# Four chunks of the second output projection's weights split inside the attention, and the two meetings around the turn of y removed

## The edit

In the attention, after the steps g = 21, 23, 25 and 28, ScalarE and VectorE each split one of the chunks 0 to 3 of the second projection's weights; `oproj_act` and `oproj_dve` then split chunks 4 to 7 only. The four early chunks go to `wf` (new names for memory that is dead by then) and `wo`; the others to the upper half of `wh_m`, `wl_m` and to `wo`. The last two meetings go. In their place TensorE waits for the last addition to `yat` before it turns, and for the low parts of tiles 0 and 1 (`o_low`) before the projection's first product, of tiles 2 and 3 before their products. The first chunks of the MLP, split ahead into `wh_m` and `wl_m`, wait for the use of the chunks that now lie there. The two hunks that take the same meetings from ScalarE and VectorE are left out.

```diff
...
         mh = ExitStack()
         sb("below", [P, 2 * KD * T + 4 * T + 4 * D], c=mh)
         H_lo = sb("H_lo", [P, 4, T], F32R, c=mh)
+        mh.close()
+        mh = ExitStack()
+        sb("before_wf", [P, 10752], c=mh)
+        wf = [sb(f"wf{k}", [P, 2, D], F32R, c=mh) for k in range(2)]
         mh.close()
         sb("heads", [P, 4 * (PAD + T)], c=ml)
         sb("align", [P, 48], c=ml)
...
             weight_lo(v, C_OUT0, 7)
 
 
-        def o_weights(k):
-            return (DM[2][:, k, :], DM[3][:, k, :]) if k < RING else (wo[k - RING][:, 0, :], wo[k - RING][:, 1, :])
+        def o_weights(first, k):
+            if first == C_OUT0:
+                pair = (DM[2][:, k, :], DM[3][:, k, :]) if k < RING else wo[k - RING]
+            else:
+                pair = (wf[0], wf[1], wo[0], wo[1], (DM[2][:, 2, :], DM[3][:, 2, :]), (DM[2][:, 3, :], DM[3][:, 3, :]), wo[2], wo[3])[k]
+            return pair if isinstance(pair, tuple) else (pair[:, 0, :], pair[:, 1, :])
 
         def weight_hi(a, first, k):
             c = first + k
             a.e.wait_ge(slot_sems[c % RING], landed(c))
-            a.sig(a.e.activation(o_weights(k)[0], slot(c), ACT.Copy), sem("w_hi"), c + 1)
+            a.sig(a.e.activation(o_weights(first, k)[0], slot(c), ACT.Copy), sem("w_hi"), c + 1)
 
         def weight_lo(v, first, k):
             c = first + k
             v.e.wait_ge(sem("w_hi"), c + 1)
-            hi, lo = o_weights(k)
+            hi, lo = o_weights(first, k)
             v.sig(v.e.tensor_tensor(lo, slot(c), hi.bitcast(F32), ALU.subtract), sem("w_lo"), c + 1)
 
         def oproj_pe(pe, first, n, turn_o=None):
             mh, ml_ = DM[:2]
-            if n == 0:
-                pe.wait_ge(sem("o_low"), 2)
+            pe.wait_ge(sem("o_low"), 2 * n + 2)
 
             def product(i, h, k):
-                wh, wl = o_weights(k)
+                wh, wl = o_weights(first, k)
                 t = slice(i * P, (i + 1) * P)
                 return mm3(pe, bank[2 * i + h][:, :], mh[:, k, t], ml_[:, k, t], wh[:, half(h)], wl[:, half(h)], k == 0, k == KD - 1)
             for k in range(KD):
...
                         ins = product(i, h, k)
                     if k == KD - 1:
                         ins.then_inc(sem("tile_done"), 1)
-            if n == 0:
-                pe.wait_ge(sem("o_low"), 4)
+            pe.wait_ge(sem("o_low"), 2 * n + 4)
             for h in range(2):
                 for k in range(KD):
                     ins = product(2, h, k)
...
             if n:
                 row_in(e, n)
                 pre_in(e, n + 1, prerow)
-                for k in range(KD):
+                for k in range(RING, KD):
                     weight_hi(a, first, k)
 
             def post(i):
...
             pre_root(a, n, 2)
             high_out(a, DM, n, 0)
             high_out(a, DM, n, 1)
-            ahead_hi(a, first + KD, first)
-            ahead_hi(a, first + KD + 1, first + 1)
+            freed = (0, 1, 2, 3) if n == 0 else (0, 0, 4, 5)
+            ahead_hi(a, first + KD, first + freed[0])
+            ahead_hi(a, first + KD + 1, first + freed[1])
             high_out(a, DM, n, 2)
             post(3)
-            ahead_hi(a, first + KD + 2, first + 2)
+            ahead_hi(a, first + KD + 2, first + freed[2])
             pre_root(a, n, 3)
-            ahead_hi(a, first + KD + 3, first + 3)
+            ahead_hi(a, first + KD + 3, first + freed[3])
             high_out(a, DM, n, 3)
 
         def oproj_dve(v, n, first):
             e = v.e
             if n:
-                for k in range(KD):
+                for k in range(RING, KD):
                     weight_lo(v, first, k)
             if n == 0:
                 e.wait_ge(sem("aux_loaded"), 32)
...
                 g.sig(dup_q(g.e, 0, i), sem("dupq_done"), i + 1)
 
         CB = 3
+        OUT_AT = {21: 0, 23: 1, 25: 2, 28: 3}
         PC_AT = {16: 0, 17: 1, 19: 2, 20: 3}
         OC_AT = {18: 0, 21: 1, 22: 2, 23: 3, 24: 4, 25: 5, 26: 6, 27: 7}
 
...
                         turned_out(e, g, i)
                     if g + 1 < NG:
                         exps(g + 1, i)
+                if g in OUT_AT:
+                    weight_hi(a, C_OUT1, OUT_AT[g])
 
         def att_dve(v):
             e = v.e
...
                     if i == 1 and g >= 2:
                         combine(g - 2)
                 cmp_dve(v, g)
+                if g in OUT_AT:
+                    weight_lo(v, C_OUT1, OUT_AT[g])
             combine(NG - 2)
             combine(NG - 1)
 
 
         def yturn_pe(pe):
+            pe.wait_ge(sem("y_added"), NG)
             for i in range(NT):
                 for k in range(KD):
                     ins = pe.transpose(bank[2 * i + k // 4][:, (k % 4) * P:(k % 4 + 1) * P], yat[:, i, k * P:(k + 1) * P], ident)
...
                 for h in range(2):
                     v.e.wait_ge(sem("high_done"), 16 + 2 * i + h + 1)
                     hi, lo, src = turned(DM, i, h)
-                    v.link(v.e.tensor_tensor(lo, src, hi.bitcast(F32), ALU.subtract))
+                    ins = v.e.tensor_tensor(lo, src, hi.bitcast(F32), ALU.subtract)
+                    v.link(ins) if h == 0 else v.sig(ins, sem("o_low"), NT + i + 1)
 
 
         block = ctx.enter_context(nc.Block())
...
             prep_pool(g)
             meet(pool, 2)
             att_pool(g)
-            meet(pool, 3)
-            meet(pool, 4)
             mlp_pool(g, C_MLP1, 1)
 
         @block.tensor
...
             proj1_pe(pe)
             meet(pe, 2)
             att_pe(pe)
-            meet(pe, 3)
             yturn_pe(pe)
-            meet(pe, 4)
             oproj_pe(pe, C_OUT1, 2)
             mlp_pe(pe, C_MLP1, 1)
 
...
```

More of the change, by code:

```diff
@@ L3024, in _ @@
             att_act(a)
-            meet(act, 3)
             yturn_act(a)
-            meet(act, 4)
             oproj_act(a, 2, C_OUT1)
@@ L3043, in _ @@
             att_dve(v)
-            meet(dve, 3)
             yturn_dve(v)
-            meet(dve, 4)
             oproj_dve(v, 2, C_OUT1)
```

## What the kernel has to compute

```python
else:
    f = u @ nsa_w_in[j]
    o_c = nsa_mixer(f, positions, ...)
    mix = o_c.astype(h.dtype) @ nsa_w_out[j]
h = h + rmsnorm(mix, norm_mix_post[layer])
u = rmsnorm(h, norm_ffn_pre[layer])
ff = jnp.square(jax.nn.relu(u @ w_ffn_up[layer])) @ w_ffn_down[layer]
h = h + rmsnorm(ff, norm_ffn_post[layer])
```

## Where the time went without the edit

| what | value |
|---|---|
| time, median of 3 (lowest to highest) | 1502.35 us (1501.84 to 1504.54) |
| profiled execution: its own time / span | 1499.11 us / 1497.3 us |
| TensorE matmul busy | 1414.3 us, 94% of the span |
| VectorE, ScalarE, GpSimd busy | 1094.7, 778.7, 343.0 us |
| chain that ended last | TensorE 83%, VectorE 10%, ScalarE 4%, issue 2% |
| granted TensorE clock, 40 slices | 9 (tenths, 90% or more) in all but the first and the one from 1085.5 to 1123.0 us, which show 8 |
| steps of the attention from 1042.27 to 1065.59 us, by ScalarE's last exponential of each | 4.66 to 4.67 us each |
| the two last such intervals (1070.25 to 1073.94, 1073.94 to 1077.84 us) | 3.69 and 3.90 us |
| last addition to `yat` on GpSimd | starts at 1083.39 us, takes 0.72 us |

### Profiler output for the unedited kernel

How to read it: one execution, slowest core, us unless ns; L and a number is a source line. 1 busy time by engine, 2 the same in 40 slices (tenths; PEclk the granted TensorE clock), 3 DMA queues, 4 the chain that set the end, 5 groups by cost and what they waited for, 6 DMA issues and landing times.

```text
span 1497.3 us, 24353 instructions
## 1 busy us (share of the span) xinstructions
PE 1414.3 (94%) x9585; PEld 1186.0 (79%) x9585; DVE 1094.7 (73%) x1759; ACT 778.7 (52%) x1346; POOL 343.0 (23%) x277
## 2 busy tenths in 40 slices
PE   5999989999899999999999998999989999999998
PEld 4777777888778788888887887888868788888886
DVE  4378656777776788888867736677548688898876
ACT  5554425444544555555445634788645555544543
POOL 0100113332202234444302001211101144434300
PEclk8999999999999999999999999999989999999999
DMA  6223200000053222233313232000043123333311
GB/s 234 85 84 89 81 14 2 2 1 31 29 197 141 85 89 71 95 112 113 113 56 112 71 127 84 2 2 2 2 141 113 60 69 111 112 113 113 112 57 57
DMA packets 33186, 119.39 MB, mean 80 GB/s; under 512 B 3760, under 2 KB 3888, under 8 KB 33072
## 3 DMA queue, kind: packets, MB, share of 16 engines
q1 hardware_dynamic: 30960, 110.94, 21.2%
q10 hardware_dynamic: 2112, 6.89, 1.3%
HBM read 115.71 MB, written 2.10 MB: 79 GB/s over the span
## 4 chain that ended last, share of the span: by engine, by line
PE 83%; DVE 10%; ACT 4%; issue 2%; DMA 0%; ACTq 0%; DVEq 0%; POOL 0%; POOLq 0%
PE bank L376 21%; PE bank L378 21%; PE bank L377 21%; PE bank L2830 2%; PE bank L2845 2%; PE bank L1196 2%; PE bank L2814 1%; PE bank L2820 1%; PE bank L1178 1%; DVE ffo L490 1%; PE bank L2413 1%; PE bank L1142 1%; PE bank L1186 1%; PE bank L2378 1%; PE bank L1082 1%
## 5 line engine op out<-in xcount | busy, mean ns | idle before, releaser
L2229 POOL TENSOR_TENSOR R<-R 128x1024 f32<-128x1024 f32 x56 | 166.9, 2980 | 311.8 <-DMA R<-in_wstream_dram 309.6
L376 PE MATMUL bank<-uh_m,wh_m 128*128 128x512 f32 (+2 forms) x576 | 213.6, 371 | 2.1 <-DVE ul_m L497 2.1
L378 PE MATMUL bank<-uh_m,wl_m 128*128 128x512 f32 (+2 forms) x576 | 213.3, 370 | 0.0
L377 PE MATMUL bank<-ul_m,wh_m 128*128 128x512 f32 (+2 forms) x576 | 213.3, 370 | 0.0
L2090 DVE TENSOR_TENSOR wl_m<-R,wh_m 128x1024 fp32r<-128x1024 f32 x104 | 137.7, 1324 | 53.6 <-ACT wh_m L1985 53.6
L376 PE MATMUL bank<-wh_m,A_hi 128*128 128x512 f32 x392 | 156.1, 398 | 7.3 <-issue 7.3
L377 PE MATMUL bank<-wl_m,A_hi 128*128 128x512 f32 x392 | 154.5, 394 | 0.0
L378 PE MATMUL bank<-wh_m,A_lo 128*128 128x512 f32 x392 | 154.4, 394 | 0.0
L1985 ACT ACTIVATE wh_m<-R 128x1024 fp32r<-128x1024 f32 x104 | 109.1, 1049 | 41.3 <-PE bank L378 38.3
L376 PEld LDWEIGHTS bank<-uh_m,wh_m 128*128 128x128 f32 x576 | 108.4, 188 | 20.5 <-DVE ul_m L497 3.0
L2114 DVE TENSOR_TENSOR ffo<-bank,ffo 128x512 f32<-128x512 f32 x180 | 115.3, 680 | 11.0 <-PE bank L378 9.8
(11 more groups left out here) (443 smaller groups left out, 3254.4 us busy)
## 6 DMA issues: line engine op xcount, KB each, us to landing
ring<-in_wstream_dram SPq DMA_DIRECT2D x136, 512.0 KB, 3.6
R<-in_wstream_dram SPq DMA_DIRECT2D x64, 512.0 KB, 4.9
rowbuf<-in_rows_dram ACTq DMA_DIRECT2D x6, 512.0 KB, 3.8
xres<-in_x_dram SPq DMA_DIRECT2D x4, 512.0 KB, 6.9
xres<-in_x_dram ACTq DMA_DIRECT2D x1, 2048.0 KB, 10.8
out_dram<-xres SPq DMA_DIRECT2D x8, 256.0 KB, 2.0
prerow<-in_rows_dram ACTq DMA_DIRECT2D x3, 512.0 KB, 5.0
con<-in_consts_dram SPq DMA_DIRECT2D x1, 873.5 KB, 13.1
```

What stands on the lines that cost most here:

```text
L376: pe.matmul(out, lh, rh, start=start, stop=False, skip_group_check=onto)
L377: pe.matmul(out, lh, rl, start=False, stop=False, skip_group_check=onto)
L378: return pe.matmul(out, ll, rh, start=False, stop=stop, skip_group_check=onto)
L2229: g.sig(e.tensor_tensor(R[:, dst, :], R[:, x, :], R[:, y, :], ALU.subtract), sem("t_sum"), 28 * c + 4 * it + k)
```

## Forecast, written ahead of the run

TensorE, standing still before the projection, was taken to set the end where the change acts. Gains of 6.2 us (gap) and 2.5 us (clock) less 1.6 us (attention) gave 7.1 us, so 1495.2 us, range 1491.8 to 1499.2.

## Measured

New time over old: 0.995, so faster.

The changed kernel takes 1495.67 us (median of 5, 1491.27 to 1496.45) against 1502.35 us (1501.84 to 1504.54). The ratio is 0.995, with a 95% interval of 0.9936 to 0.9964, so 6.7 us are gained and the change is clear of the noise.

A forecast was written before the change was run, and what follows sets the result against it.

The forecast's parts named there:

- The size of the gap: Between turn of y and projection: first product waits only for low parts of tiles 0 and 1, starting 6.2 us sooner.
- The clock: First products behind the gap: with the gap at 1.2 us the clock holds, giving back 2.5 us.
- Chunks 4 to 7: Projection, behind the turn: split at 1.25 us each against 2.7 us of products per chunk, they don't hold TensorE up.
- The meeting of all engines ahead of the turn: Before the turn of y: removing it gives nothing, since the turn waits for the last addition to y either way.
- The price in the attention: Four early splits: 0.2 us each after steps 21, 23 and 25, 1.0 us after 28; 1.6 us lost in all.
- room on VectorE alone: Attention steps: VectorE's 1.51 us wait for TensorE hides most of the splits after steps 21, 23 and 25.
- The prediction's way to a slower kernel: Attention loop held for both halves of each split, 9.3 us, and the clock still falls: 1505.5 us; chance of slower 0.03.

## Review

### Why the prediction was right

The kernel takes 6.7 us less, where 7.1 were predicted. The main cause is that TensorE no longer stands still for 7.43 us between the turn of y and the output projection. From the start of the turn to the first product it took 11.14 us before and takes 4.68 us now (6.5 us gained); with the gap gone the granted clock held at 2.4 GHz, so the first 48 products take 11.03 us instead of 13.50 (2.5 us gained); and the four splits in the attention cost 2.9 us. That makes 6.1 us of the 6.7, read from one profiled execution of each kernel.

- The size of the gap. The prediction let the first product wait for four of VectorE's eight low parts of y and came to 6.2 us; 6.5 us were measured. It wants both halves of the change. With the meetings put back TensorE waited 4.05 us for VectorE's last low part (first product 7.75 us after the turn starts). With the early splits taken out it waited 5.84 us for the first chunk's low part (9.56 us). In those two kernels the stretch from step 21 of the attention to the end of the first 48 products was 0.3 and 2.5 us shorter than before (the medians 2.1 and 3.4 us); with both halves it was 6.1.
- The clock. The prediction took the slow products for a result of the gap: 2.5 us, and 2.47 were measured. That idle time is the cause, and not the splits and loads that run beside the products, was shown in the kernel without early splits. There 40 products that nobody uses were put into the gap: the first real product came as late as ever (9.63 us), the granted clock stayed at 1.00, and the 48 products took 11.03 us instead of 12.65. In this case's rows the granted clock was 0.50 to 0.53 behind gaps of 7.4, 5.8 and 4.05 us and 1.00 behind one of 0.97 us. The Trainium skill states that the throttled state is the default and that activity releases it ("TensorE: Matmul & The Clock Gate", Part 1). The rows behind these gaps agree; two other profiles also show a fall during the turn of y itself, which is told at the end.
- Chunks 4 to 7, split behind the turn at 1.25 us each against 2.7 us of products per chunk, did not hold TensorE up, as predicted: from the first product on (1093.95 us) TensorE has no wait in the rows up to 1129 us.
- The meeting of all engines ahead of the turn was worth nothing, as predicted: the turn starts 0.06 us after the last addition to y ends (1088.49 + 0.72 us, and 1089.27 us), with the meeting it was 0.13 us.
- The price in the attention is the term that was mis-sized: 1.6 us were predicted (0.2 us for each of the first three splits, 1.0 for the fourth), 2.9 measured (0.9 for the three, 2.0 from step 27 on). With the splits cut to 8 of 1024 columns the attention was back to within 0.2 us of its old length, although the loads of the weights still ran there at 47 GB/s, so the price is the two engines' time. The prediction looked for room on VectorE alone, its wait of 1.51 us for TensorE in a step, and gave ScalarE's half no price of its own; that step failed. ScalarE makes the high part ahead of a copy of turned probabilities that TensorE waits for. In the first three splits this copy came 1.69 us after the start of the last exponential instead of 1.23 to 1.42, and TensorE's products behind it 0.2 to 0.4 us late each time. In step 28 the copy was due after 0.61 us, and TensorE stood 1.00 us for it. That is read from the rows and not tried by itself.
- The other part of the fourth split's price is the order on VectorE. The wait of 1.5 us that was to hide the low part went to waiting for the high part (2.1 us in step 28), and the low part's 1.23 us came when the next maximum was due. In the first three splits the step behind gave this back: with the low part moved a step later they cost 0.9 us all the same. From step 27 on that move took 0.9 of the 2.0 us away, and with the fourth split after step 27 instead of 28 it cost 1.2 us.
- The two errors of size (0.3 us too little gained, 1.3 us too little lost) make 7.1 into 6.1 us. The medians show 6.7. That they come within 0.4 us of the predicted 7.1 is in part luck. The 0.6 us between 6.1 and 6.7 don't show in this stretch; outside it single executions differ by more than that, and where they come from is open.

The prediction's way to a slower kernel was four splits that each stop the attention's loop for both halves, and a clock that falls all the same. It came true in a part only: the fourth split came near the first (2.0 of 2.33 us), and the clock held.

### What to carry to other kernels

A gap ahead of a product can have two chains that end close together, here the weights' split and a meeting of all engines: take away one and the other sets the start, so price each alone and both together before choosing. New work has a price on each engine that does it: look at which operation stands behind it there, and whether TensorE waits for that one. Idle time of an engine hides new work only if its input is there when the idle time begins; for a pair such as a high and a low part, look at when the first half ends, and set the pair where the steps behind it have time to give back. A short wait of TensorE costs more than itself when the clock falls in it, which the granted clock of the stretch behind the wait shows.

### What the runs showed of the hardware

Behind a gap of 4.05 us on TensorE the granted clock was 0.50 for the next 5.7 us; behind one of 0.97 us it stayed at 1.00. The slow stretch did not grow with the gap: it lasted 5.7, 3.8 and 5.2 us behind gaps of 4.05, 5.84 and 7.43 us. Products of no use in the gap (40 of 128x256, 4.9 us busy) held the clock at 1.00 and were worth 1.6 us, without the wait being any shorter.

In two kernels, that with the low part a step later and that with the fourth split after step 27, the clock fell while TensorE was busy with the turn (32 transposes in 5.38 us instead of 3.71, granted clock 0.66 and 0.69 over it). It was still at 1.00 when the turn started, behind an idle time of 1.98 us, and fell 0.6 to 0.8 us later. The same turn behind the same idle time ran at 1.00 in the changed kernel's profile. Why it fell in these two is open, and a single profile does not show how often it falls there.
